# Two-layer mLSTM and sparse-attention decoder step: the convolution's input products are taken from the raw x, and the norm is applied around them

**Profiler page.** One profiled execution on the slowest core, in us unless ns is written; L12 is line 12 of the kernel. 1 busy time (PEld: TensorE's weight loads), 2 busy tenths in 40 slices (PEclk: granted clock), 3 DMA queues, 4 the chain that ended last, 5 costly groups with the idle time before them and its releaser, 6 DMA issues. The chain is left out here.

```text
span 2081.4 us, 34572 instructions
## 1 busy us (share of the span) xinstructions
PE 1964.0 (94%) x14490; PEld 1784.9 (86%) x14490; DVE 979.3 (47%) x1696; ACT 672.9 (32%) x1315; POOL 107.6 (5%) x148
## 2 busy tenths in 40 slices
PE   6999988889999999999989999888899999999997
PEld 5877865569999999999977788655799999999996
DVE  6334656733355442444363256566333555424434
ACT  4523236742223221222234222466322332212221
POOL 0021221000000000000001122200000000000000
PEclk9989988989999999999999899889899999999998
DMA  4202352012222223222131122610222222222221
GB/s 180 101 31 67 102 161 84 1 53 91 91 82 92 84 89 105 83 90 92 62 114 41 41 77 92 194 41 4 78 84 92 87 87 92 82 92 90 83 92 44
DMA packets 47531, 174.18 MB, mean 84 GB/s; under 512 B 6442, under 2 KB 6474, under 8 KB 46930
## 3 DMA queue, kind: packets, MB, share of 16 engines
q1 hardware_dynamic: 40178, 142.71, 21.3%
q0 software_dynamic: 7200, 29.27, 4.2%
HBM read 161.37 MB, written 14.71 MB: 85 GB/s over the span
## 5 line engine op out<-in xcount | busy, mean ns | idle before, releaser
L835 PE MATMUL ps<-xh,late_w 128*128 128x272 f32 x3840 | 645.3, 289 | 1.8 <-ACT slab L1508 1.8
L835 PEld LDWEIGHTS ps<-xh,late_w 128*128 128x128 f32 x3840 | 544.7, 189 | 2.5 <-issue 2.3
L1614 DVE TENSOR_TENSOR late_w<-ring,late_w 128x1024 fp32r<-128x1024 f32 x196 | 240.2, 1225 | 644.4 <-ACT late_w L1307 644.4
L1307 ACT CAST late_w<-ring 128x1024 fp32r<-128x1024 f32 x196 | 205.3, 1047 | 716.3 <-PE ps L835 716.2
L835 PE MATMUL ps<-xl,late_w 128*128 128x272 f32 x1920 | 397.4, 288 | 0.0
L835 PEld LDWEIGHTS ps<-xl,late_w 128*128 128x128 f32 x1920 | 303.2, 189 | 0.0
L835 PE MATMUL ps<-ah,late_w 128*128 128x272 f32 x1408 | 234.7, 288 | 0.0
L835 PEld LDWEIGHTS ps<-ah,late_w 128*128 128x128 f32 x1408 | 198.7, 188 | 0.0
L1481 ACT ACTIVATE slab<-ps,stat 128x31 f32<-128x31 f32 (+5 forms) x204 | 84.6, 451 | 81.3 <-DVE stat L1872 81.2
L835 PE MATMUL ps<-mh,late_w 128*128 128x272 f32 x576 | 98.8, 288 | 0.0
L1102 PE MATMUL ps<-const,slab 128*128 128x128 f32 (+1 forms) x384 | 63.5, 308 | 25.4 <-ACT slab L1491 25.4
(11 more groups left out here) (329 smaller groups left out, 2967.9 us busy)
## 6 DMA issues: line engine op xcount, KB each, us to landing
ring<-in_W SPq DMA_DIRECT2D x258, 512.0 KB, 3.4
slab<-in_pages POOLq DMA_DIRECT2D x64, 128.0 KB, 2.5
slab<-in_c POOLq DMA_DIRECT2D x8, 512.0 KB, 4.4
out_sC<-slab POOLq DMA_DIRECT2D x8, 512.0 KB, 3.0
slab<-in_win POOLq DMA_DIRECT2D x2, 2048.0 KB, 8.0
out_oldwin<-in_cwin POOLq DMA_DIRECT2D x2, 2016.0 KB, 13.4
xT<-in_xT SPq DMA_DIRECT2D x8, 272.0 KB, 4.6
out_y<-slab SPq DMA_DIRECT2D x8, 272.0 KB, 2.1
```

Source lines behind the costliest of these rows:

```text
L835: mm = pe.matmul(out[:, a, :], w[:, k * P:(k + 1) * P], x[:, a * NHALF:(a + 1) * NHALF], start=start, stop=stop)
L1307: act.copy(hi, ring[:, u % RING, 0:hi.shape[1]]).then_inc(wh_ready, 1)
L1614: dve.tensor_tensor(lo, ring[:, u % RING, 0:hi.shape[1]], hi.bitcast(F32), ALU.subtract).then_inc(wl_ready, 1)
```

**Starting point.**

| what | value |
|---|---|
| time, median of 3 runs | 2091.85 us (2085.9 to 2091.96) |
| profiled execution, span from the first to the last instruction | 2081.4 us |
| PE (TensorE matmul) busy | 1964.0 us, 94% |
| DVE (VectorE) busy | 979.3 us, 47% |
| ACT (ScalarE) busy | 672.9 us, 32% |
| POOL (GpSimd) busy | 107.6 us, 5% |
| mean granted TensorE clock | 0.956 |

**Reference program.**

```python
def rmsnorm(x, g):
    xf = x.astype(jnp.float32)
    y = xf * lax.rsqrt(jnp.mean(xf * xf, axis=-1, keepdims=True) + EPS) * g.astype(jnp.float32)
    return y.astype(x.dtype)

def causal_conv(u, buf, w, b):
    T = u.shape[1]
    xp = jnp.concatenate([buf.astype(u.dtype), u], axis=1)
    y = b + sum(xp[:, j:j + T] * w[j] for j in range(M_CONV))
    return jax.nn.silu(y), xp[:, T:]

def layer_step(x, ...):
    h = rmsnorm(x, W['norm1_g'][l])
    u, v, o, ig, fg, q, kv, ng, ga, gb = split_cols(h @ W['w_in'][l])
    # u (512 wide) goes through causal_conv into the mLSTM's q and k
    ...
    x = x + merged.astype(x.dtype) @ W['w_out'][l]
    g_ff, u_ff = jnp.split(rmsnorm(x, W['norm2_g'][l]) @ W['w_ffn_up'][l], 2, axis=-1)
    x = x + (jax.nn.silu(g_ff) * u_ff) @ W['w_ffn_down'][l]
```

**Modification.** The u products read x instead of h. Their weights are multiplied by the norm's channel gain g in the ring slot, by VectorE, before TensorE reads them: in the first layer among the start's additions of squares, in the second layer between the last down products of the layer before. The first u product (of each layer) stands ahead of the sum of squares n1; the other three follow it. The token factor is applied by VectorE as it reads each u out of PSUM (take_u), in place of ScalarE's copies. In the first layer the loads of x are interleaved with those of the first weight units. The splits and the convolution on VectorE and ScalarE are put in a new order. The declaration of one semaphore is left out here.

```diff
@@ -54,7 +54,7 @@
 RING = 4
 UCOLS = 1024
 
-GROUPS = ([("n1", 0)] + [("u", m) for m in range(4)] + [(w, n) for w in ("kv", "v") for n in range(3)]
+GROUPS = ([("u", 0), ("n1", 0)] + [("u", m) for m in range(1, 4)] + [(w, n) for w in ("kv", "v") for n in range(3)]
           + [(w, h) for h in range(MH) for w in ("mq", "mk")]
           + [("aw", 0)] + [("kw", i) for i in range(TT)] + QK_TAIL
           + [(w, m) for m in range(KC) for w in ("ga", "gb", "a", "b")]
@@ -632,9 +633,16 @@
                     unit_used(*divmod(at - RING, len(UNITS)), sp)
                 sp.dma_start(ring[:, at % RING, :], W_in[layer, n]).then_inc(unit_landed[at % RING], 16)
 
+            def load_x(chunks):
+                for k in chunks:
+                    sp.dma_start(xT[:, k, :], xT_in[:, k, :]).then_inc(x_landed[k], 16)
+
             if layer == 0:
                 scales(0)
+                load_x(range(2))
             for n in range(len(UNITS)):
+                if layer == 0 and n == 1:
+                    load_x(range(2, KC))
                 if layer == 0 and n == 2:
                     small_rest(0)
                 if layer == 0 and n == RING:
@@ -786,18 +794,6 @@
                 for s in range(4):
                     pe.wait_ge(pair_free[s], (q - s + 3) // 4)
 
-            def product(key, unit_key, src, kcs, ready=None):
-
-                w = landed(unit_key).rearrange("p (k m) -> p k m", m=P)
-                out = begin(key)
-                for k in range(kcs):
-                    if ready is not None:
-                        pe.wait_ge(ready[0], since(layer, ready[0], ready[1] + k + 1))
-                    for a in range(2):
-                        mm = pe.matmul(out[:, a, :], w[:, k, :], src[:, k, a * NHALF:(a + 1) * NHALF],
-                                       start=(k == 0), stop=(k == kcs - 1))
-                return mm
-
             def norm_sum(key, base):
 
                 out = begin(key)
@@ -844,17 +840,32 @@
                 pe.wait_ge(raw_stored, since(n, raw_stored, 32))
                 pe.wait_ge(nsa_stored, since(n, nsa_stored, 48))
 
+            if layer:
+                all_stored(layer - 1)
+
+            def raw_product(m):
+
+                pe.wait_ge(u_scaled, since(layer, u_scaled, m + 1))
+                w = landed(("u", m)).rearrange("p (k m) -> p k m", m=P)
+                out = begin(("u", m))
+                for k in range(KC):
+                    if m == 0 and layer == 0:
+                        pe.wait_ge(x_landed[k], 16)
+                    elif m == 0:
+                        read_out(layer - 1, pe, ("dn", KC + k))
+                    for a in range(2):
+                        mm = pe.matmul(out[:, a, :], w[:, k, :], xT[:, k, a * NHALF:(a + 1) * NHALF],
+                                       start=(k == 0), stop=(k == KC - 1))
+                mm.then_inc(pair_done, 1)
+
+            raw_product(0)
             if layer == 0:
                 pe.wait_ge(start_added, KC - 1)
             else:
-                all_stored(layer - 1)
                 pe.wait_ge(sq_used, since(layer, sq_used, 0))
             norm_sum(("n1", 0), None)
-            def fm(kind, m, src=hT, kcs=KC, ready=None):
-                product((kind, m), (kind, m), src, kcs, ready=ready).then_inc(pair_done, 1)
-
-            for m in range(4):
-                fm("u", m, ready=(h_ready, 0))
+            for m in range(1, 4):
+                raw_product(m)
 
             def sweep(name, n, step, width):
 
@@ -1321,19 +1332,12 @@
                 act.wait_ge(conv_ready, since(layer, conv_ready, m + 1))
                 act.activation(cT[:, m, :], ctmp[:, m % 2, :], ACT.Silu).then_inc(c_ready, 1)
 
-            for m in range(4):
-                if m < 3:
-                    split_high(m)
-                out, free = done(("u", m))
-                act.copy(upad[:, m, 3:3 + NHALF], out[:, 0, :])
-                act.copy(upad[:, m, 3 + NHALF:3 + SEQ], out[:, 1, 0:SEQ - NHALF])
-                us = upad[:, m, 3 + SEQ:UW].rearrange("p (b t) -> p b t", b=DECB)
-                act.copy(us[:, :, 3:7], out[:, 1, SEQ - NHALF:NHALF].rearrange("p (b t) -> p b t", b=DECB)).then_inc(free, 1)
-                if m in (1, 2):
-                    conv_out(m - 1)
-
+            for m in range(3):
+                split_high(m)
             act.wait_ge(xl_ready, since(layer, xl_ready, KC))
             split_high(VSPLIT)
+            conv_out(0)
+            conv_out(1)
             split_high(VSPLIT + 1)
             conv_out(2)
             conv_out(3)
@@ -1583,6 +1587,13 @@
                     act.wait_ge(up_scaled, since(layer, up_scaled, m + 1))
                     act.activation(sg[:, m % 2, :], sg[:, m % 2, :], ACT.Silu).then_inc(silu_ready, 1)
 
+        def scale_u(dve, layer, m):
+
+            u = unit_of(layer, ("u", m))
+            dve.wait_ge(unit_landed[u % RING], 16 * (u // RING + 1))
+            w = ring[:, u % RING, :].rearrange("p (k m) -> p k m", m=P)
+            dve.tensor_tensor(w, w, bc(sml("n1g").unsqueeze(2), [P, KC, P]), ALU.mult).then_inc(u_scaled, 1)
+
         def vector_layer(dve, layer):
             steps = dve_steps
 
@@ -1619,21 +1630,38 @@
                 link(dve.tensor_copy(hi, t))
                 dve.tensor_tensor(lo, t, hi.bitcast(F32), ALU.subtract).then_inc(ready, 1)
 
-            dve.wait_ge(scales_landed, since(layer, scales_landed, 16))
             read_out(layer, dve, ("n1", 0))
             link(dve.reciprocal(rstd[:, :], rstd[:, :]))
+
+            def take_u(m):
+
+                out, free = done(("u", m))
+                us = upad[:, m, 3 + SEQ:UW].rearrange("p (b t) -> p b t", b=DECB)
+                dve.tensor_tensor(upad[:, m, 3:3 + NHALF], out[:, 0, :], rstd[:, 0:NHALF], ALU.mult)
+                dve.tensor_tensor(upad[:, m, 3 + NHALF:3 + SEQ], out[:, 1, 0:SEQ - NHALF], rstd[:, NHALF:SEQ], ALU.mult)
+                dve.tensor_tensor(us[:, :, 3:7], out[:, 1, SEQ - NHALF:NHALF].rearrange("p (b t) -> p b t", b=DECB),
+                                  rstd[:, SEQ:N].rearrange("p (b t) -> p b t", b=DECB), ALU.mult).then_inc(free, 1)
+
+            dve.wait_ge(u_stored, since(layer, u_stored, 0))
+            dve.wait_ge(history_ready, since(layer, history_ready, 1))
+            take_u(0)
             for k in range(KC):
                 dve.scalar_tensor_tensor(out=hT[:, k, :], in0=xT[:, k, :], scalar=sml("n1g")[:, k:k + 1], in1=rstd[:, :],
                                          op0=ALU.mult, op1=ALU.mult).then_inc(h_ready, 1)
 
+            take_u(1)
             for k in range(KC):
                 dve.wait_ge(xh_ready, since(layer, xh_ready, k + 1))
                 dve.tensor_tensor(xl[:, k, :], hT[:, k, :], xh[:, k, :].bitcast(F32), ALU.subtract).then_inc(xl_ready, 1)
 
-            dve.wait_ge(history_ready, since(layer, history_ready, 1))
             cw = sml("cw", "p (c j) -> p c j", c=4)
+            take_u(2)
+            for m in range(3):
+                split_low(m)
+            take_u(3)
             for m in range(4):
-                split_low(m)
+                if m == 1:
+                    split_low(VSPLIT)
                 read_out(layer, dve, ("u", m))
                 if m >= 2:
                     dve.wait_ge(c_ready, since(layer, c_ready, m - 1))
@@ -1979,6 +2007,10 @@
                             add_square(m, 0)
                     if name == "dn" and m > KC:
                         add_square(m - KC, 1)
+                    if name == "dn" and KC + 3 <= m < KC + 7 and layer + 1 < DEPTH:
+                        if m == KC + 3:
+                            dve.wait_ge(scales_landed, since(layer + 1, scales_landed, 16))
+                        scale_u(dve, layer + 1, m - KC - 3)
                 elif name == "n2":
                     read_out(layer, dve, key)
                     link(dve.reciprocal(rstd[:, :], rstd[:, :]))
@@ -2005,8 +2037,6 @@
         with nc.Block() as block:
             @block.sync
             def _(sp):
-                for k in range(KC):
-                    sp.dma_start(xT[:, k, :], xT_in[:, k, :]).then_inc(x_landed[k], 16)
                 for layer in range(DEPTH):
                     sync_layer(sp, layer)
                 for k in range(KC):
@@ -2047,10 +2077,15 @@
                 dve.memset(ones[:, :], 1.0)
                 dve.memset(eps[:, :], EPS)
                 for k in range(1, KC):
+                    if k == 2:
+                        dve.wait_ge(scales_landed, 16)
+                        scale_u(dve, 0, 0)
                     dve.wait_ge(start_squared, k + 1)
                     if k >= 2:
                         dve.wait_ge(start_added, k - 1)
                     dve.tensor_tensor(acc[:, :], acc[:, :], sq[:, k % 2, :], ALU.add).then_inc(start_added, 1)
+                for m in range(1, 4):
+                    scale_u(dve, 0, m)
                 for layer in range(DEPTH):
                     vector_layer(dve, layer)
                 dve.wait_ge(fin_root, 1)
```

(3 more changed lines are left out.)

**Effect.** Run time went down by 1.0%.

The changed kernel took 2066.2 us (median of 4 runs, 2064.12 to 2071.52) beside 2089.38 us for the kernel before (2085.9 to 2091.96): a ratio of 0.9895, 95% interval 0.9875 to 0.9915. That is 23.2 us less; forecast were 11, from 2091.85 to 2081, with 2075 as the lower end. The profiled execution took 2064.12 us, its span is 2062.4 us.

The account below looks back on a forecast made before the run. TensorE was taken to bound the kernel, with the change acting where it waits at each layer's start. 16 us saved less 5 returned gave 11 net, from 2091.85 to 2081 us, range 2075 to 2087.

Parts of the forecast that it names:

- First layer, 8 to 9 us saved: First layer's start: raw x lets the first u product start near 8 us and end near 17; 8 to 9 us saved.
- the estimate for the sum and three further products: First layer's start: after the first u product, the sum and three products of 7.8 us, ending at 41.5.
- Second layer, 7.4 to 7.8 us saved: Second layer's start: first u product follows the last down product, root chain hides under the next; removes 7.4 to 7.8 us.
- unequal lengths of the norm's sum: First layer's start: the same sum took 2.18 us there and 1.15 later, so the clock is probably not yet up.
- 2 to 3 us of new waiting per layer, 5 in all: Value product, each layer: waits for the late-freed key-value pair, 2 to 3 us per layer, 5 returned.
- That chain: Behind the u products: four convolutions, Silu, then key-value reads; some 19.7 us behind the products' end, against 16.0 before.
- these tiles cover part of the delay: Value product: its first tiles cover part of the delay of the key-value pair; no size given.
- VectorE blocking on a late unit, 10 us a layer: Down products or convolution: VectorE blocks on a late weight unit, TensorE waits 10 us a layer, 2096 us; slower 0.04.
- The level: Whole kernel: the time before the change from which 11 us net were taken, 2091.85 to 2081.

**Why the forecast had the direction and mechanism right, and the size wrong.**

The main cause of the gain is that TensorE no longer stands still at each layer's start while squares, root and reciprocal are worked out. In the second layer it also no longer runs at half clock behind that standstill. A start is the time from the program's begin, or from the end of the first layer's last down product, to the first key-value product. The two starts went from 49.8 and 39.7 us to 41.2 and 29.9, 18.4 us together. With TensorE made to wait for the reciprocal again in both layers, and all else of the change kept, the kernel took 2092.76 us beside 2087.54 for the kernel before: nothing of the gain was left. With the wait put back in the second layer alone, that start took 39.2 us again. The relief of ScalarE and the new order of the splits were still in place in both of these runs, so they alone do not bring the gain.

The forecast was 16 us saved at the two starts, 5 returned by new waiting, 11 net, from 2091.85 to 2081. The traces show 18.4 saved and 1.6 us of new waiting, 16.8 net, which from 2091.85 gives 2075. The steps that failed are two sizes: the new waiting (5 forecast, 1.6 measured) and the second layer's saving (7.4 to 7.8 forecast, 9.82 measured). Point by point:

- *First layer, 8 to 9 us saved.* About right: 8.54. The first u product began at 9.22 rather than 8, and ended at 18.69 rather than 17, and the estimate for the sum and three further products made up for it (their end at 41.61, forecast 41.5). That is in part luck: in three other executions with the first layer as changed, this start took 41.7, 42.1 and 42.3 us, so 7.5 to 8.1 saved, with first products that began at 9.07 to 10.45 and took 9.09 to 10.65 us.
- *Second layer, 7.4 to 7.8 us saved.* Too small: 9.82. The idle time was counted well (7.83), but the four u products were kept at the old 31.1 us. They take 29.7 without the idle time ahead of them, because the granted clock no longer drops: it was 0.50 when the old products began and is 1.00 throughout the new start. With the wait for the reciprocal put back but filled with products whose results are not used, the start took 37.1 us in place of 39.2, so about 2 us are the clock's. The forecast used unequal lengths of the norm's sum as a sign of a cold clock in the first layer, and did not ask what clock the old products of the second layer had.
- *2 to 3 us of new waiting per layer, 5 in all.* This is the term that was mis-sized most: 0.8 per layer, 1.6 in all. The convolutions now all stand behind the u products, so ScalarE reads the key-value product late, and the value product waits for the PSUM pair that this reading frees. That chain was right (the first pair came free 19.4 us behind the end of the u products, forecast 19.7). But the value product does not need that pair until it has done two tiles, 18.7 us behind the same point. The forecast said that these tiles cover part of the delay and did not work out how much; the wait is the difference between two times that are nearly equal, and the estimate of it came out three times too large.
- *VectorE blocking on a late unit, 10 us a layer.* It did not happen: the four scalings in the second layer took 1.2 us each among the down products, and TensorE has no idle time in the whole second start.
- *The level.* The sum was taken from a median of three runs of which two, near 2091.9, were high for it. Later the same kernel before had medians of 2087.54 and 2085.88. And the changed kernel's first four runs came out low: repeated, it took 2070.32 us, 15.6 under the kernel before, where the first comparison has 23.2. Of these 23 us the traces show 17 to 19 for the change. The remainder fits the granted clock in the rest of the program, where the change leaves TensorE's work as it was: two executions of the changed kernel had spans of 2062.4 us at a mean clock of 0.958 and 2069.9 at 0.954. For the first runs of the kernel before only the traced one has a clock on record, so this part is not shown run by run. Why the rest gets a lower clock in one execution and not in another stays open.

The Trainium skill, page "TensorE: Matmul & The Clock Gate", section "Why this matters for your kernels", warns against longer idle gaps between bursts of matmuls, since the clock falls back in them. Our traces agree for the gap behind the sum in the second start (5.37 us in the kernel before, 4.45 with the wait put back: granted clock 0.91 over the start, and 1.00 when the gap was filled). The gap of 2.46 us before the sum alone left it at 1.00. By this page the second layer's term would have been larger from the start.

**What to carry to other kernels.**

A factor per token commutes with a product over channels, so the product can run before the factor is known; what it saves is the stretch in which the engine stood still, plus the clock lost after standing still, so read the granted clock of the stretch behind a gap as well as the gap. When a change delays a reader, set the time at which its result is first needed beside the time at which it comes, to the tenth of a microsecond, before any waiting is charged. And compare the stretches that a change touches separately from the rest of the program: here the starts repeat within half a microsecond between the two traced executions of the changed kernel, and the rest differs by 7.

**What the runs showed of the hardware that was not expected.**

- The rest of the program, the same instructions, took 1991.3 us (987.13 + 1004.13) in one execution and 1998.3 (990.32 + 1007.98) in another, and the difference is TensorE's busy time (1897.6 and 1905.7 us). The mean granted clock tells the two apart, 0.958 and 0.954.
- TensorE's first work of the program runs slower although the column of the granted clock prints 1.00 there: the norm's sum takes 2.18 us as the first work at 11.54 or 14.04, and 1.15 in the second layer; the first u product takes 9.47 us in the first layer and 7.50 in the second. The cause is not shown.
